# Attention in a hybrid layer: the order of row maximum, remainder and output copy on VectorE and ScalarE

## The edit

`opens(k)` is true where a turn has scores behind it and the values' product of some half's first tile falls due; that is so for 31 turns, each the turn at index 3 of a half (16 of five-tile halves, 15 of nine-tile ones). At these turns TensorE made the scores ahead of the product before, and still does; the test is now a function that VectorE's program uses too. VectorE now takes `row_max` of these scores ahead of the turn's remainder; before, it took it behind. On ScalarE the copy of an "o" turn's columns moves from its own turn to the next one, behind that turn's rounded copy.

```diff
+        def opens(k):
+
+            return k in qk_after and any(turns[n][2] == 0 for n in pv_after[k])
+
...
                     turn(k)
-                    opens = any(turns[n][2] == 0 for n in pv_after[k])
-                    if opens and k in qk_after:
+                    if opens(k):
                         qk(qk_after[k])
                     for n in pv_after[k]:
                         pv(n)
-                    if not opens and k in qk_after:
+                    if k in qk_after and not opens(k):
                         qk(qk_after[k])
...
+                def columns_out(k):
+                    s = turns[k][1]
+                    act.wait_ge(s_t, k + 1)
+                    to, j = (ObT, s // 4 - 4) if sparse(s) else (OaT, s // 4)
+                    act.copy(to[:, j, 512 * (s % 2):512 * (s % 2 + 1)], bank_of(k)).then_inc(s_oe, 1)
+
...
                         act.copy(pH[n % RING][:, lo:512], bank_of(k)[:, lo:512]).then_inc(s_ld, 1)
+                    if k and turns[k - 1][0] == "o":
+                        columns_out(k - 1)
+                    if kind == "o" and k == len(turns) - 1:
+                        columns_out(k)
                     for before in pv_after[k]:
...
                         act.copy(oT[done % 2][:, :], ps[:, 7, :]).then_inc(s_ot, 1)
-                    if kind == "o":
-                        act.wait_ge(s_t, k + 1)
-                        to, j = (ObT, s // 4 - 4) if sparse(s) else (OaT, s // 4)
-                        act.copy(to[:, j, 512 * (s % 2):512 * (s % 2 + 1)], bank_of(k)).then_inc(s_oe, 1)
                     if k - 1 in qk_after:
                         exp(qk_after[k - 1])
...
                     kind, s, t = turns[k]
+                    if opens(k):
+                        row_max(qk_after[k])
                     if kind == "p":
...
                         dve.tensor_reduce(otmp[s % 2][:, :, :], both, AX.X, ALU.add).then_inc(s_qa, 1)
-                    if k in qk_after:
+                    if k in qk_after and not opens(k):
                         row_max(qk_after[k])
```

## The program it belongs to

```python
# branch A: latent attention, 8 heads      # branch B: sparse attention, 8 heads
s = (einsum('bqhd,bkhd->bhqk', qn, k_nope)
     + einsum('bqhr,bkr->bhqk', qr, k_rope)) * scale_a
s = where(mask, s, NEG_INF)                # B: plus T5 bias, masked to the top 256 keys
p = softmax(s, axis=-1)
o = einsum('bhqk,bkhd->bqhd', p, v)
```

## Baseline

| | |
|---|---|
| time, median of 3 runs | 1539.87 us (1538.39 to 1541.5) |
| profiled execution: its time, its span | 1545.47 us, 1543.7 us |
| TensorE matmul, busy of the span | 1380.2 us (89%) |
| VectorE / ScalarE / GpSimd, busy of the span | 1030.1 us (67%) / 665.7 us (43%) / 420.1 us (27%) |
| TensorE matmul, busy in 550 to 902 us (attention turns) | 317.25 of 352 us |
| VectorE, ScalarE, busy in the same stretch | 242.29, 227.10 us |

### One profiled run, no edit

The page is one execution under the profiler, slowest core; times in us unless marked ns, Lnnn a source line. Parts: engine busy times, 40 slices in busy tenths (PEclk is TensorE's granted clock), DMA queues, the critical chain, the costliest instruction groups (busy, mean ns, idle before and its releaser), DMA issues. The chain is left out here.

```text
span 1543.7 us, 21819 instructions
## 1 busy us (share of the span) xinstructions
PE 1380.2 (89%) x7326; PEld 1128.7 (73%) x7327; DVE 1030.1 (67%) x1950; ACT 665.7 (43%) x1179; POOL 420.1 (27%) x476
## 2 busy tenths in 40 slices
PE   5989999999999989998988889999728999999950
PEld 3779788789989567777777768899726777777730
DVE  4448999999940856677777754433357877777727
ACT  4357323312211356666666651112106666666622
POOL 1100334412121044444554213200021333323213
PEclk8999999999999989999999989999858999999985
DMA  6040411132232003004332054222275999999718
GB/s 201 28 148 25 144 59 48 62 102 76 96 101 85 1 1 77 1 1 105 96 98 70 1 164 155 87 105 73 79 301 214 343 361 348 367 375 374 292 43 326
DMA packets 88702, 217.40 MB, mean 141 GB/s; under 512 B 24784, under 2 KB 49904, under 8 KB 76328
## 3 DMA queue, kind: packets, MB, share of 16 engines
q1 hardware_dynamic: 77200, 190.45, 35.5%
q0 software_dynamic: 9216, 16.80, 2.9%
q10 hardware_dynamic: 2200, 9.02, 1.5%
HBM read 193.05 MB, written 44.73 MB: 154 GB/s over the span
## 5 line engine op out<-in xcount | busy, mean ns | idle before, releaser
L421 PE MATMUL ps<-hHi,g_lead 128*128 128x512 f32 (+2 forms) x480 | 184.6, 385 | 8.6 <-DVE g_rest L818 7.4
L1305 DVE TENSOR_TENSOR pL<-ps,pH 128x512 fp32r<-128x512 f32 (+3 forms) x224 | 127.0, 573 | 93.6 <-ACT pH L1242 91.4
L315 DVE TENSOR_SCALAR_CACHE_REDUCE mask<-score,cand 128x272 bf16<-128x272 f32 (+6 forms) x224 | 185.5, 892 | 4.6 <-DVE cand L334 4.4
L2214 DVE TENSOR_TENSOR w_rest<-wgu,w_lead 128x1024 fp32r<-128x1024 f32 x128 | 156.0, 1223 | 45.2 <-ACT w_lead L2161 44.0
L422 PE MATMUL ps<-hLo,g_lead 128*128 128x512 f32 (+2 forms) x480 | 183.9, 383 | 0.0
L423 PE MATMUL ps<-hHi,g_rest 128*128 128x512 f32 (+2 forms) x480 | 182.9, 381 | 0.0
L2161 ACT CAST w_lead<-wgu 128x1024 fp32r<-128x1024 f32 x128 | 134.4, 1055 | 38.1 <-PE ps L2107 38.1
L732 POOL TENSOR_TENSOR g_rest<-g_raw,g_lead 128x2048 fp32r<-128x2048 f32 x12 | 55.6, 4630 | 299.6 <-ACT g_lead L588 299.6
L1242 ACT CAST pH<-ps 128x512 fp32r<-128x512 f32 (+3 forms) x224 | 105.7, 491 | 56.1 <-PE ps L1187 55.6
L2105 PE MATMUL ps<-w_lead,x_lead 128*128 128x512 f32 x256 | 114.2, 446 | 6.0 <-DVE w_rest L2214 6.0
L2127 PE MATMUL ps<-wd,hmT 128*128 128x512 f32 x256 | 115.3, 593 | 1.6 <-DVE hmT L2237 1.0
(11 more groups left out here) (349 smaller groups left out, 3452.2 us busy)
## 6 DMA issues: line engine op xcount, KB each, us to landing
wgu<-in_w_exp_gate SPq DMA_DIRECT2D x32, 1024.0 KB
wgu<-in_w_exp_up SPq DMA_DIRECT2D x32, 1024.0 KB
wd<-in_w_exp_down SPq DMA_DIRECT2D x32, 1024.0 KB
g_raw<-in_w_in SPq DMA_DIRECT2D x16, 1024.0 KB, 5.6
gates_d<-stage SPq DMA_DIRECT2D x32, 256.0 KB, 2.0
gt<-gates_d SPq DMA_DIRECT2D x32, 256.0 KB, 3.0
rel_d<-rel_s ACTq DMA_DIRECT2D x1, 4672.0 KB
KR<-kb_d SPq DMA_DIRECT2D x16, 260.0 KB, 6.3
```

Of the source, the lines that this page charges most:

```text
L315: return dve.tensor_scalar(mask[:, OFF[i]:OFF[i + 1]], score[:, OFF[i]:OFF[i + 1]], thr, 0.0, op, ALU.add, accum_out=cnt[:, i:i + 1])
L421: pe.matmul(dst, x[0], y[0], start=(k == 0), stop=False)
L1305: dve.tensor_tensor(pL[n % RING][:, lo:512], bank_of(k)[:, lo:512], pH[n % RING][:, lo:512].bitcast(F32), ALU.subtract).then_inc(s_rs, 1)
L2214: dve.tensor_tensor(w_rest[u][:, :, 2 * part:2 * part + 2, :], wgu[u][:, :, 2 * part:2 * part + 2, :], w_lead[part][:, :, :, :].bitcast(F3 ...
```

## On the chip

The kernel now needs 1.8% less time.

The changed kernel took 1513.41 us (1510.63 to 1514.26) where the kernel before took 1540.68 us in the same sitting: a ratio of 0.9821, 95% interval 0.9803 to 0.9839. The profiled execution took 1513.32 us, its span is 1511.5 us, 32.2 us shorter than that of before; the median of before moved between sittings (1540.68, 1543.25 and 1544.58 us). The profiled execution of before took 1545.47 us, longer than each of the four that were timed beside the changed kernel (1538.39 to 1542.16 us), so the two traces lie further apart than the medians.

The account below looks back on a forecast made before the run. The prediction took TensorE to bound the attention stage, stopping mainly for the exponential. Gains of 8.0 + 5.6 + 3.6 = 17 us, less 1 us for banks freed later, led to 1524 us, range 1518 to 1531.

Parts of the forecast that it names:

- Where the time lies: Attention stage: the first transposes of a nine-tile half wait for the last score block's exponential, 27.3 us over 16 halves.
- What the stops are worth: Nine-tile halves: exponential 1.0 us earlier in 8 dense, 1.4 us in 4 sparse, 0.9 us in 4 sparse; 17 us.
- That the remainders, taken later, would cost 1 us: Attention turns: remainders come later, but TensorE uses them three turns on; 1 us taken off for banks freed later.
- The later copy of the columns: Four sparse halves where this copy stood between two rounded copies: exponential 0.9 us earlier, 3.6 us in all.
- That the whole gain lies within TensorE's idle time: Attention stage: all 17 us of the gain was to fall within TensorE's idle time.

## Looking back

### Why the forecast had the direction right and the size wrong

The main cause, as measured: TensorE used to stop at the start of each nine-tile half (the second, longer half of a head) for the exponential of the 912-wide block of scores. VectorE took that block's row maximum too late, behind a remainder (what the rounded copy of some probabilities leaves over) that itself waited for ScalarE's rounded copy. With the maximum ahead, these waits fell from 27.3 to 4.8 us, and with the stops went the six stretches, 23.9 us in all, in which TensorE ran at 1.2 instead of 2.4 GHz. With the maximum moved and nothing else the kernel took 1511.73 us against 1543.25; with the columns' copy moved and nothing else 1539.74.

- *Where the time lies* was right: the stop at the head of a nine-tile half, and the chain of scores, row maximum, exponential and transposes ahead of it. In a dense head the maximum now starts 0.04 us behind its scores instead of 1.10 us, and the stop is 0.18 us instead of 1.23 us.
- *What the stops are worth* was put too low: 17 us. The waits fell by 22.5 us, 9.7 in dense heads (forecast 8.0) and 12.8 in sparse ones (forecast 9.2). In the four sparse halves without a copy of columns a stop became 1.5 us shorter (forecast 1.4). In the four with one it fell from 1.7 us to nothing (forecast 0.9), but part of that is only moved: TensorE stops 0.65 us for the copied columns just ahead of it.
- *That the remainders, taken later, would cost 1 us* had the wrong sign. TensorE's waits for a remainder that frees a bank fell from 3.9 to 0.4 us, 2.2 us with the maximum alone.
- *The later copy of the columns* was counted only as a smaller gain of the exponential behind it; that the copy now holds its bank longer was put at nothing. It brought 3.3 us of new waits and won back 1.8 us of waits for remainders; side by side the kernel with both parts took 1512.53 us, with the maximum alone 1510.91, ranges that overlap.
- *That the whole gain lies within TensorE's idle time*, so that its work takes as long as before, was the step that failed, and in the two traces the largest miss. The same 2067 matmuls were busy for 316.25 us before and 306.31 after, 9.9 us less, as the six half-clock stretches are gone. That the stops bring these stretches was shown by filling them: with useless transposes ahead of the wait in the kernel before, and ScalarE idle as long as before for the maximum, the clock stayed full from 558 to 895 us and the time fell from 1543.25 to 1536.51 us. The granted clock was 0.50 or 0.51 in all six stretches and 1.00 in those between. The Trainium skill, "TensorE: Matmul & The Clock Gate", section "What's actually happening", says that the array's clock has two levels, the low one being its state when idle, released by activity. The rows agree on the two levels; in them the low one also stands behind stops of about 2 us, while TensorE is at work again.

In the profiled executions the sum closes: 23.1 us of idle time and 9.9 us of busy time make the 33.0 us by which the attention stretch is shorter (351 to 318). The timed gain was 27.3 us in the first sitting and 32.1 us (1544.58 to 1512.53) in the last; the two differ mostly by the kernel before. That kernel is not steady: of 15 executions in one sitting the six longest (1544.65 to 1545.91 us) had a mean granted clock of 0.946, the four shortest (1539.66 to 1540.76 us) 0.953; the mean is over the whole program. Its traced execution, 1545.47 us at 0.946, is like the long ones, so the 9.9 us are probably more than its median execution lost to half clock; how much that one lost, no trace shows.

### What to carry to other kernels

When a stop of TensorE is to be taken away, look at the granted clock in the stretch just behind the stop, too: a stop costs its length and, where the rows show half clock behind it, the slower work that follows. On an engine that works its list in order, put first what stands on the chain to the bottleneck, and last what has three turns to spare. Moving a copy later also holds its PSUM bank longer, so see who wants that bank next.

### What was not expected of the hardware

The clock fell behind stops of about 2 us, and in the midst of work: behind a stop of 2.24 us that ended at 842.55 us, with full work from then on, the granted clock was 0.50 from 844.1 to 847.5 us, and eight transposes took 1.91 us. In the kernel with the stops filled the same eight took 1.03 us.

Not each stop was followed by such a stretch. In the trace of the kernel before, all five stops of 2.08 to 2.25 us were, one of the four of 1.7 us, and none of the seven of 1.23 to 1.26 us. With the copy of the columns moved alone, only two of the five stops of 2.08 to 2.22 us were, and one of 1.32 us. So the length of a stop does not decide it alone, and what else does, these runs do not show.
